# Norms of the HGRN and mLSTM heads: sums on one row per head, spread over the partitions by a product

## Chip, core and metric

The kernel runs on one NeuronCore of a Trainium2 chip. The metric is the device time of one execution in microseconds, the median over several runs. The kernel before has a median of 2506.62 us.

## What is computed

A decoder trunk of two layers over 256 prompt tokens and 64 sampled tokens (8 sequences of 8), 320 columns in all. Each layer mixes tokens by an HGRN branch (8 heads of width 128) and an mLSTM branch (4 heads of width 256), merges both with gates, and is followed by a feed-forward part: dense in layer 0, eight experts in layer 1. The change touches only the two norms of the heads:

```python
def rms_norm_heads(x, g):
    return x * lax.rsqrt(jnp.mean(x * x, -1, keepdims=True) + EPS) * g

def layer_norm_heads(x, g):
    xc = x - jnp.mean(x, -1, keepdims=True)
    return xc * lax.rsqrt(jnp.mean(xc * xc, -1, keepdims=True) + EPS) * g
...
    o_a = rms_norm_heads(o_a, a_norm_g.reshape(A_HEADS, A_DV)) * jax.nn.silu(ag.astype(f32)).reshape(bsz, seq, A_HEADS, A_DV)
    y_a = o_a.reshape(bsz, seq, A_WIDTH_V).astype(x.dtype) @ w_pa
...
    h_b = jax.nn.sigmoid(bo.astype(f32)).reshape(bsz, seq, B_HEADS, B_DH) * layer_norm_heads(h_b, b_norm_g.reshape(B_HEADS, B_DH))
    y_b = h_b.reshape(bsz, seq, B_WIDTH).astype(x.dtype) @ w_pb
    merged = jax.nn.sigmoid(ga) * y_a + jax.nn.sigmoid(gb) * y_b
```

## The kernel before

Activations lie with the width on the partitions and the 320 tokens on the free axis. Every engine's program is written out by hand in Python order; an engine waits on counting semaphores of the others. Projections multiply a weight unit of 1 MB with the activations, each in a high and a rest part of type fp32r: three products for each of 8 slices, so 24 matmuls of 320 columns for one output of 128 rows (`project`, lines 513 to 515), 8 such outputs for one weight matrix. A unit is loaded by SyncE into a ring of four places (line 2289), ScalarE copies its high part (`unit_high`, line 1085), VectorE makes the rest (`unit_rest`, line 1549). There are three homes for the high parts, so the split of a unit waits for TensorE to be done with the unit three before it.

The eight PSUM banks are dealt out by name: "G" has banks 0 and 1, "L" 2 to 4, "M" 5 and 6, "S" bank 7. `claim` takes the next bank of a group in turn and lets TensorE wait until its last user has been read.

Stretches of one layer's mixer that matter here, in TensorE's order:

- The sums of squares of the HGRN heads, "rms": ScalarE squares the outputs `oA` (line 1416), and `head_sums` (line 675) multiplies each head's squares with a matrix of ones, so that the sum stands on all 128 partitions. Each head takes a bank of "M", and ScalarE takes the square root of it (line 1419) before the bank is free.
- The sampled loop, `sampled_mlstm`, 8 steps of one sequence each. A step has 8 products with the stored state (line 798), then 4 pairs of products for the new state, one pair for each head in a bank of "M" (line 807). VectorE adds each to the state (line 2088); SyncE stores the new state (line 2296) and loads the next unit in its ring place. Within each step VectorE also norms one HGRN head (`hgrn_norm`: reciprocal, line 2070, two products, lines 2072 and 2075) and makes the rest of the head before (`hgrn_rest`, line 2079); ScalarE makes the high part of the head (line 1425). POOL starts the loop once the last "rms" is done.
- After it, `inter_turned` (line 817) turns the state products, which ScalarE has copied out of PSUM (line 1432), and two transposes (lines 824 and 825) make rows. Then the projections "pa", "ga", "bo", "gb", "pb", "wo" follow, with the mLSTM heads' means ("muB") after "pa" and their variances ("varB") after "ga".
- "varB" is again `head_sums`: four heads, two slices each, with the ones matrix, into the two banks of "M"; ScalarE takes the roots (line 1460) after the sigmoids and the split of the last "ga" outputs. VectorE takes the reciprocal of all four heads (line 2130), multiplies 8 slices (line 2133), and goes on to the rests that the "bo" outputs call for (`next_rest("bo", i, m)`). Then it multiplies with the gate (line 2140), once "bo" is complete.

An fp32 matmul stands in the trace as two rows (two passes); an fp32r matmul is one row.

Of the kernel before, what the change touches and what calls it, by code (L numbers as in the profile page):

```python
# [6 lines left out]
P = 128  # L7
# [173 lines left out]
def build(nc, I, O, table):  # L181
    ctx = ExitStack()
    with ctx:
# [23 lines left out]
        def place(n):  # L207
            a = cursor[0]
            cursor[0] += n
            return a  # L210
# [82 lines left out]
        rsA = view(a_x + 4 * H, KC, T)  # L293
# [38 lines left out]
        rsB = view(a_x, HB, T)  # L332
# [77 lines left out]
        lbt = view(place(KC), KC)  # L410
        yrow = view(a_v, 3, D)
# [90 lines left out]
        def _(pe):  # L502
# [284 lines left out]
            def sampled_mlstm(l):  # L787

                inter = [claim(pe, "L", l, "interB", i) for i in range(2)]
                for b in range(DB):  # L790
# [10 lines left out]
                    mm.then_inc(*pe_s.done("interB", l, b))  # L801
                    pe.wait_ge(*po_s.at("kmB", l, b))
# [186 lines left out]
            for l in range(DEPTH):  # L989
# [76 lines left out]
        def _(act):  # L1066
# [236 lines left out]
            for l in range(DEPTH):  # L1303
# [113 lines left out]
                for h in range(HA):  # L1417
                    act.wait_ge(*pe_s.at("rms", l, h))
                    nc.scalar.activation(rsA[:, h, :], of(l, "rms", h)[:, 0:T], ACT.Sqrt, bias=eps, scale=1.0 / P)\
                        .then_inc(*free(ac_s, l, "rms", h))  # L1420
                table[("act", "rsA", l)] = ac_s.count
# [36 lines left out]
                for h in range(HB):  # L1458
                    act.wait_ge(*pe_s.at("varB", l, h))
                    nc.scalar.activation(rsB[:, h, :], of(l, "varB", h)[:, 0:T], ACT.Sqrt, bias=eps, scale=1.0 / 256)\  # L1460
                        .then_inc(*free(ac_s, l, "varB", h))
                table[("act", "rsB", l)] = ac_s.count
# [41 lines left out]
        def _(dve):  # L1504
# [344 lines left out]
            for l in range(DEPTH):  # L1849
# [232 lines left out]
                for b in range(DB):  # L2082
                    c0 = unit_at(l, "C", b)[0].rearrange("p (h v) -> p h v", h=HB)
                    dve.wait_ge(*pe_s.at("interB", l, b))
                    for h in range(HB):
                        dve.wait_ge(*pe_s.at("dC", l, b, h))
                        c = c0[:, h, :]
                        nc.vector.scalar_tensor_tensor(c, c, decB[:, h, b:b + 1], of(l, "dC", b, h), ALU.mult, ALU.add)\
                            .then_inc(*free(dv_s, l, "dC", b, h))
                    table[("dve", "newC", l, b)] = dv_s.count  # L2090
                    if b == 0:
                        dve.wait_ge(*ac_s.at("rsA", l))
                        dve.wait_ge(*ac_s.at("silu g", l))
                    hgrn_norm(b)
                    if b > 0:
                        hgrn_rest(b - 1)
# [32 lines left out]
                dve.wait_ge(*ac_s.at("rsB", l))  # L2129
                nc.vector.reciprocal(rsB, rsB).then_inc(*dv_s.done())  # L2130
                settle()
                for c in range(KC):
                    nc.vector.scalar_tensor_tensor(hB[:, c, :], rsB[:, c // 2, :], col("bn", l, c), hB[:, c, :],
                                                   ALU.mult, ALU.mult).then_inc(*dv_s.done())
                settle()
                for i in range(2):
                    for m in range(4):
                        next_rest("bo", i, m)
                dve.wait_ge(*ac_s.at("bo", l))
# [54 lines left out]
        def _(pool):  # L2194
            nc.gpsimd.memset(ident, 0.0).then_inc(*po_s.done())
            nc.gpsimd.memset(ones, 1.0).then_inc(*po_s.done())
            nc.gpsimd.memset(eps, EPS).then_inc(*po_s.done())
            nc.gpsimd.memset(keep, 1.0).then_inc(*po_s.done())
# [3 lines left out]
                                    pattern=[[-1, P]], channel_multiplier=1).then_inc(*po_s.done())  # L2202
            for dst, v in ((keep, 0.0), (drop, NEG)):
# [4 lines left out]
            for l in range(DEPTH):  # L2208
# [29 lines left out]
                pool.wait_ge(*pe_s.at("rms", l, HA - 1))  # L2238
# [213 lines left out]
```

## Time and profile before

| | |
|---|---|
| median of 3 runs | 2506.62 us (2504.64 to 2511.58) |
| the profiled execution | 2505.04 us |
| its span, first to last instruction | 2503.3 us |
| TensorE busy | 2325.5 us, 93% of the span |
| VectorE, ScalarE, POOL busy | 1607.0, 1153.9, 119.6 us |
| mean granted TensorE clock | 0.961 |
| layer 0: rms to the end of "gb" | 406 to 614 us |
| layer 1: rms to the end of "gb" | 1331 to 1543 us |

The span is the time between the first and the last instruction on the core; the execution's own time is 1.7 us longer. A timeline row gives start, duration, engine, line, operation, result and operands, the count, and in brackets the idle time before with what ended it. The stretches table gives for each stretch its length, the busy time of each engine with its number of instructions, and the granted TensorE clock (1.00 is 2.4 GHz, 0.50 is 1.2 GHz).

### The profile page before, as it was taken

Reading aid. Unit: us, or ns where it says so; the run is one execution under the profiler, and the core shown is the slowest. Engines: PE = TensorE matmul, PEld = TensorE weight load, DVE = VectorE, ACT = ScalarE, POOL = GpSimd, SP = SyncE. Lnnn points to the kernel's source line nnn. Section 1 sums busy time; section 2 is a strip of 40 time slices with the busy share of each in tenths; the row PEclk is TensorE's granted clock in tenths of the full one; section 3 lists DMA queues with packets and bytes.
Section 4 is the critical chain, followed back from the end, with each engine's and each line's share of the span. In section 5 each row is a group of like instructions: output and inputs, shape, how many; then the busy total and the mean of one; then the engine's idle time right before and its main releaser. Section 6 shows DMA issues by size and latency. Waiting matters only on the chain.

```text
span 2503.3 us, 31442 instructions
## 1 busy us (share of the span) xinstructions
PE 2325.5 (93%) x13220; PEld 2036.5 (81%) x13220; DVE 1607.0 (64%) x1814; ACT 1153.9 (46%) x1154; POOL 119.6 (5%) x99
## 2 busy tenths in 40 slices
PE   7899999999889998889999899889999999999996
PEld 6788776789889997878866789778888888888884
DVE  5755645745554425755646655468988979889893
ACT  4443221234243325343221243356766767767673
POOL 1000022100000000000203000000000000000000
PEclk9999999999999998999889999989999999999998
DMA  5222342734434442223333634469988999989980
GB/s 163 68 89 94 97 141 71 230 117 152 152 101 154 141 128 81 72 89 106 117 96 114 214 103 150 169 227 329 363 327 324 367 324 368 330 321 365 330 325 22
DMA packets 312717, 471.14 MB, mean 188 GB/s; under 512 B 15082, under 2 KB 189434, under 8 KB 312568
## 3 DMA queue, kind: packets, MB, share of 16 engines
q1 hardware_dynamic: 312476, 469.04, 54.5%
q8 instruction: 107, 1.75, 0.3%
q14 instruction: 42, 0.34, 0.0%
q10 hardware_dynamic: 92, 0.00, 0.0%
HBM read 439.10 MB, written 29.92 MB: 187 GB/s over the span
## 4 chain that ended last, share of the span: by engine, by line
PE 49%; DVE 4%; ACT 2%; DMA 1%; issue 1%; DVEq 0%; SPq 0%; POOL 0%; ACTq 0%; POOLq 0%
PE bank L507 10%; PE bank L509 10%; PE bank L508 10%; PE bank L513 3%; PE bank L514 3%; PE bank L515 3%; PE bank L857 2%; PE bank L798 1%; PE bank L833 1%; PE bank L906 1%; PE bank L807 1%; DMA out_c_sample<-weights 1%; PE bank L675 1%; PE bank L665 1%; PE bank L702 0%
## 5 line engine op out<-in xcount | busy, mean ns | idle before, releaser
L1703 DVE TENSOR_TENSOR unit_rest<-weights,unit_high 128x2048 fp32r<-128x2048 f32 x198 | 452.1, 2289 | 85.2 <-ACT unit_high L1208 84.7
L1208 ACT ACTIVATE unit_high<-weights 128x2048 fp32r<-128x2048 f32 x198 | 379.3, 1919 | 159.0 <-PE bank L509 153.7
L1549 DVE TENSOR_TENSOR mixer_rest<-weights,mixer_high 128x2048 fp32r<-128x2048 f32 x96 | 219.6, 2289 | 240.0 <-ACT mixer_high L1085 240.0
L513 PE MATMUL bank<-tokens_in_high,mixer_high 128*128 128x320 f32 x896 | 286.3, 320 | 8.2 <-DVE tokens_in_rest L2186 6.4
L507 PE MATMUL bank<-unit_high,tokens_high 128*128 128x512 f32 (+1 forms) x768 | 290.7, 379 | 2.0 <-DVE tokens_rest L1709 2.0
L509 PE MATMUL bank<-unit_high,tokens_rest 128*128 128x512 f32 (+1 forms) x768 | 287.0, 374 | 0.0
L508 PE MATMUL bank<-unit_rest,tokens_high 128*128 128x512 f32 (+1 forms) x768 | 286.5, 373 | 0.0
L514 PE MATMUL bank<-tokens_in_rest,mixer_high 128*128 128x320 f32 x896 | 281.9, 315 | 0.0
L515 PE MATMUL bank<-tokens_in_high,mixer_rest 128*128 128x320 f32 x896 | 280.8, 313 | 0.0
L1085 ACT ACTIVATE mixer_high<-weights 128x2048 fp32r<-128x2048 f32 x96 | 183.0, 1907 | 113.4 <-PE bank L515 41.2
L513 PEld LDWEIGHTS bank<-tokens_in_high,mixer_high 128*128 128x128 f32 x896 | 174.0, 194 | 9.5 <-DVE tokens_in_rest L2186 6.9
L514 PEld LDWEIGHTS bank<-tokens_in_rest,mixer_high 128*128 128x128 f32 x896 | 172.5, 192 | 0.6 <-issue 0.4
L515 PEld LDWEIGHTS bank<-tokens_in_high,mixer_rest 128*128 128x128 f32 x896 | 172.3, 192 | 0.0
L1703 DVE TENSOR_TENSOR unit_rest<-arena,unit_high 128x2048 fp32r<-128x2048 f32 x66 | 150.9, 2290 | 29.5 <-ACT unit_high L1208 29.2
L509 PEld LDWEIGHTS bank<-unit_high,tokens_rest 128*128 128x128 f32 x768 | 145.1, 189 | 25.8
L507 PEld LDWEIGHTS bank<-unit_high,tokens_high 128*128 128x128 f32 x768 | 145.2, 189 | 25.3 <-DVE tokens_rest L1709 2.1
L508 PEld LDWEIGHTS bank<-unit_rest,tokens_high 128*128 128x128 f32 x768 | 145.2, 189 | 23.5
L1208 ACT ACTIVATE unit_high<-arena 128x2048 fp32r<-128x2048 f32 x66 | 126.6, 1920 | 52.3 <-PE bank L509 52.3
L507 PE MATMUL bank<-unit_high,hidden_high 128*128 128x512 f32 x352 | 137.3, 390 | 1.1 <-DVE hidden_rest L1727 1.1
L509 PE MATMUL bank<-unit_high,hidden_rest 128*128 128x512 f32 x352 | 137.2, 390 | 0.0
L508 PE MATMUL bank<-unit_rest,hidden_high 128*128 128x512 f32 x352 | 137.2, 390 | 0.0
L1070 ACT ACTIVATE arena<-bank 128x320 f32<-128x320 f32 (+2 forms) x72 | 35.3, 490 | 218.7 <-PE bank L515 133.2
(399 smaller groups left out, 4619.6 us busy)
## 6 DMA issues: line engine op xcount, KB each, us to landing
weights<-in_w_in SPq DMA_DIRECT2D x72, 1024.0 KB, 5.0
weights<-in_w_ex_gate SPq DMA_DIRECT2D x67, 1024.0 KB, 6.4
weights<-in_w_ex_up SPq DMA_DIRECT2D x66, 1024.0 KB, 6.3
weights<-in_w_ex_down SPq DMA_DIRECT2D x65, 1024.0 KB, 6.7
arena<-in_w_ex_down SPq DMA_DIRECT2D x23, 1024.0 KB, 6.7
arena<-in_w_ex_up SPq DMA_DIRECT2D x22, 1024.0 KB, 6.2
arena<-in_w_ex_gate SPq DMA_DIRECT2D x21, 1024.0 KB, 6.6
weights<-in_state_mlstm_c SPq DMA_DIRECT2D x16, 1024.0 KB, 6.0
```

The lines of the kernel that those rows point to most:

```text
L507: nc.tensor.matmul(out, xh, wh, start=start, stop=False)
L508: nc.tensor.matmul(out, xh, wl, start=False, stop=False)
L509: return nc.tensor.matmul(out, xl, wh, start=False, stop=stop)
L513: nc.tensor.matmul(out, wh, xh, start=start, stop=False)
L514: nc.tensor.matmul(out, wh, xl, start=False, stop=False)
L515: return nc.tensor.matmul(out, wl, xh, start=False, stop=stop)
L857: nc.tensor.matmul(bank[5 + k // 4][:, chunk(k % 4)], xtk[:, t, chunk(k)], selm[x % 2][:, t, :], start=t == 0, stop=t == 2)
L1070: nc.scalar.activation(dst, of(l, name, i, m)[0:rows, 0:cols], ACT.Copy)\
L1085: nc.scalar.activation(split_at_home(l, *u)[0], place_, ACT.Copy).then_inc(*ac_s.done("unit high", l, *u))
L1208: nc.scalar.activation(high[n % MOE_SPLIT], raw[n % MOE_RAW], ACT.Copy).then_inc(mo_high, 1)
L1549: nc.vector.tensor_tensor(wl, unit_at(l, *u)[0], wh, ALU.subtract).then_inc(*dv_s.done("unit rest", l, *u))
L1703: nc.vector.tensor_tensor(rest[n % MOE_SPLIT], raw[n % MOE_RAW], high[n % MOE_SPLIT], ALU.subtract)\
```

## The change

The sums of squares no longer go to all partitions. `head_rows` multiplies the squares with an 8-column (or 4-column) window of `one_of`, a matrix of zeros with one column of ones, so that head h's sum lands on row h of one bank; all heads accumulate in that bank. ScalarE takes one square root of 8 rows (or 4 rows), VectorE one reciprocal of them. `head_spread` then multiplies the rows with a one-hot column of the identity, repeated 128 times, so that row h stands on all partitions of a bank, and VectorE's product reads it there. `rms` thus takes one bank of "M" in place of eight claims, `varB` one in place of four; the spreads of the HGRN heads use "G", those of the mLSTM heads "M".

```diff
+            def head_rows(l, name, src, n, each, *ready):
+                pe.wait_ge(*ac_s.at(*ready))
+                out = claim(pe, "M", l, name)[0:n, 0:T]
+                for h in range(n):
+                    for c in range(each):
+                        mm = nc.tensor.matmul(out, one_of[:, 7 - h:7 - h + n], src[:, each * h + c, :],
+                                              start=h == 0 and c == 0, stop=h == n - 1 and c == each - 1)
+                mm.then_inc(*pe_s.done(name, l))
+
+            def head_spread(l, name, src, n, h, pool):
+                pe.wait_ge(*dv_s.at(name, l))
+                out = claim(pe, pool, l, name, h)
+                nc.tensor.matmul(out[:, 0:T], ident[0:n, h:h + 1].broadcast_to([n, P]), src, start=True, stop=True)\
+                    .then_inc(*pe_s.done(name, l, h))
...
                     mm.then_inc(*pe_s.done("interB", l, b))
+                    if b > 0:
+                        head_spread(l, "rsA", rsA, HA, b - 1, "G")
                     pe.wait_ge(*po_s.at("kmB", l, b))
...
-                head_sums(l, "rms", sqA, HA, 1, ac_s, "sqA", l)
+                head_rows(l, "rms", sqA, HA, 1, "sqA", l)
                 sampled_mlstm(l)
+                for h in (HA - 1,):
+                    head_spread(l, "rsA", rsA, HA, h, "G")
                 inter_turned(l)
...
-                head_sums(l, "varB", sqB, HB, 2, ac_s, "sqB", l)
+                head_rows(l, "varB", sqB, HB, 2, "sqB", l)
                 project_all("bo", xh, xl)
+                for h in range(HB):
+                    head_spread(l, "rsB", rsB, HB, h, "M")
                 project_all("gb", xh, xl)
...
-                    nc.vector.reciprocal(rsA[:, h, :], rsA[:, h, :]).then_inc(*dv_s.done())
-                    settle()
-                    nc.vector.scalar_tensor_tensor(oA[:, h, :], rsA[:, h, :], col("an", l, h), oA[:, h, :],
+                    dve.wait_ge(*pe_s.at("rsA", l, h))
+                    nc.vector.scalar_tensor_tensor(oA[:, h, :], of(l, "rsA", h)[:, 0:T], col("an", l, h), oA[:, h, :],
...
                     if b == 0:
-                        dve.wait_ge(*ac_s.at("rsA", l))
+                        dve.wait_ge(*ac_s.at("free", l, "rms"))
+                        nc.vector.reciprocal(rsA, rsA).then_inc(*dv_s.done("rsA", l))
                         dve.wait_ge(*ac_s.at("silu g", l))
-                    hgrn_norm(b)
-                    if b > 0:
-                        hgrn_rest(b - 1)
+                    else:
+                        hgrn_norm(b - 1)
+                    if b > 1:
+                        hgrn_rest(b - 2)
+                hgrn_norm(HA - 1)
+                hgrn_rest(HA - 2)
                 unit_rest(l, FIRST_HALF)
...
-                dve.wait_ge(*ac_s.at("rsB", l))
-                nc.vector.reciprocal(rsB, rsB).then_inc(*dv_s.done())
-                settle()
-                for c in range(KC):
-                    nc.vector.scalar_tensor_tensor(hB[:, c, :], rsB[:, c // 2, :], col("bn", l, c), hB[:, c, :],
-                                                   ALU.mult, ALU.mult).then_inc(*dv_s.done())
-                settle()
+                dve.wait_ge(*ac_s.at("free", l, "varB"))
+                nc.vector.reciprocal(rsB, rsB).then_inc(*dv_s.done("rsB", l))
                 for i in range(2):
                     for m in range(4):
                         next_rest("bo", i, m)
+                for c in range(KC):
+                    dve.wait_ge(*pe_s.at("rsB", l, c // 2))
+                    ins = nc.vector.scalar_tensor_tensor(hB[:, c, :], of(l, "rsB", c // 2)[:, 0:T], col("bn", l, c), hB[:, c, :],
+                                                         ALU.mult, ALU.mult)
+                    ins.then_inc(*(free(dv_s, l, "rsB", c // 2) if c % 2 else dv_s.done()))
```

On ScalarE the eight (four) roots become one each. POOL fills `one_of` with two memsets at the start, and waits for the one "rms" signal before the loop.

The order of instructions shows where the spreads stand. TensorE at the end of the sampled loop, before:

```order
L798 MATMUL bank<-weights,arena 64x256 x8
L807 MATMUL bank<-arena 128x256 x8
L817 MATMUL bank<-arena 128x64 x8
L824 MATMUL bank<-arena 64x128
L825 MATMUL bank<-arena 8x128
L513 MATMUL bank<-hgrn_out_high,mixer_high_57 128x320
```

and now, where line 693 is the product of `head_spread`, 816 and 827 are the former 798 and 807, 837 is the former 817:

```order
L816 MATMUL bank<-weights,arena 64x256 x8
L693 MATMUL bank<-arena 128x320
L827 MATMUL bank<-arena 128x256 x8
L693 MATMUL bank<-arena 128x320
L837 MATMUL bank<-arena 128x64 x8
L844 MATMUL bank<-arena 64x128
L845 MATMUL bank<-arena 8x128
L514 MATMUL bank<-hgrn_out_high,mixer_high_57 128x320
```

One spread has come between the two groups of a step, in steps 1 to 7, and one more behind the loop. TensorE at the border of "bo" (mixer_high_60) and "gb" (mixer_high_57), now:

```order
L514 MATMUL bank<-tokens_in_high,mixer_high_60 128x320
L515 MATMUL bank<-tokens_in_rest,mixer_high_60 128x320
L516 MATMUL bank<-tokens_in_high,mixer_rest_54 128x320
L693 MATMUL bank<-arena 128x320 x4
L514 MATMUL bank<-tokens_in_high,mixer_high_57 128x320
L515 MATMUL bank<-tokens_in_rest,mixer_high_57 128x320
L516 MATMUL bank<-tokens_in_high,mixer_rest_51 128x320
```

Before, the first three rows and the last three stood next to each other (as lines 513 to 515); the four spreads have come between them. VectorE from the last rest that "ga" calls for to the gate product, before:

```order
L1549 TENSOR_TENSOR mixer_rest_53<-weights,mixer_high_58 128x2048
L2130 RECIPROCAL arena<-arena 128x1280
L2133 SCALAR_TENSOR_TENSOR arena<-arena 128x320 x8
L1549 TENSOR_TENSOR mixer_rest_54<-weights,mixer_high_60 128x2048
L1549 TENSOR_TENSOR mixer_rest_51<-weights,mixer_high_57 128x2048
L1549 TENSOR_TENSOR mixer_rest_52<-weights,mixer_high_58 128x2048
L1549 TENSOR_TENSOR mixer_rest_53<-weights,mixer_high_60 128x2048
L2140 TENSOR_TENSOR arena<-arena 128x2560
```

and now:

```order
L1569 TENSOR_TENSOR mixer_rest_53<-weights,mixer_high_58 128x2048
L2153 RECIPROCAL arena<-arena 4x320
L1569 TENSOR_TENSOR mixer_rest_54<-weights,mixer_high_60 128x2048
L1569 TENSOR_TENSOR mixer_rest_51<-weights,mixer_high_57 128x2048
L1569 TENSOR_TENSOR mixer_rest_52<-weights,mixer_high_58 128x2048
L1569 TENSOR_TENSOR mixer_rest_53<-weights,mixer_high_60 128x2048
L2159 SCALAR_TENSOR_TENSOR arena<-bank,arena 128x320 x8
L2164 TENSOR_TENSOR arena<-arena 128x2560
```

The eight products have moved behind the four rests, and they read a bank.

## Rows read from the trace of the kernel before

**Rows 1.** The page: busy time of each engine, its share of the span.

```profile
PE 2325.5 (93%) x13220; PEld 2036.5 (81%) x13220; DVE 1607.0 (64%) x1814; ACT 1153.9 (46%) x1154; POOL 119.6 (5%) x99
```

**Rows 2.** Stretches: length, PE, PEld, DVE, ACT, POOL busy, clock, DMA, GB/s.

```profile
406.25:410.50 4.25, 4.25 (x8) 2.40 (x9) 0.00 (x0) 2.83 (x4) 0.00 (x0) 0.50 0.00 0
413.90:474.75 60.85, 60.09 (x256) 39.78 (x256) 47.48 (x58) 6.45 (x11) 25.37 (x22) 1.00 0.62 203
481.44:486.40 4.96, 4.96 (x19) 4.96 (x20) 3.15 (x3) 0.00 (x0) 0.00 (x0) 0.51 0.88 245
486.40:499.20 12.80, 11.83 (x80) 11.37 (x79) 5.94 (x6) 3.93 (x3) 0.00 (x0) 1.00 0.69 233
549.05:557.10 8.05, 6.04 (x20) 3.96 (x19) 2.79 (x2) 5.18 (x7) 0.00 (x0) 0.84 0.40 131
557.10:585.40 28.30, 28.30 (x192) 28.30 (x191) 18.82 (x12) 10.09 (x12) 0.00 (x0) 0.98 0.35 112
1417.78:1421.50 3.72, 3.72 (x15) 3.72 (x16) 0.25 (x1) 0.00 (x0) 0.00 (x0) 0.55 1.04 350
```

**Rows 3.** Timeline of TensorE, from the mLSTM heads to "gb", both layers.

```profile
382.60 0.80 PE L718 MATMUL bank<-arena 4*128 4x320 f32 x2
383.25 0.84 PE L721 MATMUL bank<-arena 4*128 4x392 f32 x2
...
406.25 7.48 PE L675 MATMUL bank<-arena 128*128 128x320 f32 x16 [2.99 <-ACT arena L1416]
...
474.75 2.00 PE L817 MATMUL bank<-arena 64*128 64x64 f32 x16
...
481.44 0.63 PE L513 MATMUL bank<-hgrn_out_high,mixer_high 128*128 128x320 f32 x1 [4.36 <-DVE mixer_rest L1549]
...
491.73 0.38 PE L513 MATMUL bank<-hgrn_out_high,mixer_high 128*128 128x320 f32 x1 [0.79 <-DVE arena L2116]
...
553.38 3.49 PE L675 MATMUL bank<-arena 128*128 128x320 f32 x8 [2.01 <-ACT arena L1460]
...
585.45 0.31 PE L513 MATMUL bank<-tokens_in_high,mixer_high 128*128 128x320 f32 x1
...
1417.78 0.39 PE L513 MATMUL bank<-hgrn_out_high,mixer_high 128*128 128x320 f32 x1 [1.80 <-DVE arena L2116]
```

**Rows 4.** Timeline of VectorE: the loop's end, and around the end of "bo".

```profile
475.53 2.15 DVE L2070 RECIPROCAL arena<-arena 128x320 f32<-128x320 f32 x1
...
479.11 2.28 DVE L1549 TENSOR_TENSOR mixer_rest<-weights,mixer_high 128x2048 fp32r<-128x2048 f32 x1
...
565.66 3.79 DVE L2133 SCALAR_TENSOR_TENSOR arena<-arena 128x320 f32<-128x320 f32 x8
...
587.92 2.29 DVE L1549 TENSOR_TENSOR mixer_rest<-weights,mixer_high 128x2048 fp32r<-128x2048 f32 x1 [4.76 <-ACT mixer_high L1085]
590.13 2.82 DVE L2140 TENSOR_TENSOR arena<-arena 128x2560 f32<-128x2560 f32 x1
```

**Rows 5.** Timeline of ScalarE: the loop's end, the end of "bo", layer 1's loads.

```profile
471.64 1.89 ACT L1085 ACTIVATE mixer_high<-weights 128x2048 fp32r<-128x2048 f32 x1
473.44 1.05 ACT L1432 ACTIVATE arena<-bank 64x512 f32<-64x512 f32 x2
...
478.82 0.47 ACT L1425 ACTIVATE hgrn_out_high<-arena 128x320 fp32r<-128x320 f32 x1 [1.27 <-DVE arena L2075]
...
585.65 0.44 ACT L1467 ACTIVATE arena<-bank 128x320 f32<-128x320 f32 x1 [3.09 <-PE bank L515]
...
1413.00 1.91 ACT L1085 ACTIVATE mixer_high<-weights 128x2048 fp32r<-128x2048 f32 x1 [6.83 <-DMA weights<-in_w_pa]
...
1421.59 1.91 ACT L1085 ACTIVATE mixer_high<-weights 128x2048 fp32r<-128x2048 f32 x1 [6.68 <-DMA weights<-in_w_pa]
```

**Rows 6.** Groups of VectorE by shape, 280 to 420 us: busy, mean ns, idle.

```profile
L1912 DVE RECIPROCAL arena<-arena 4x320 f32<-4x320 f32 x1 | 2.1, 2141 | 1.0 <-ACT arena L1362 1.0
L2036 DVE SCALAR_TENSOR_TENSOR arena<-bank,arena 128x320 f32<-128x320 f32 x4 | 2.0, 492 | 16.8 <-PE bank L760 16.8
```

More of the change, by code:

```diff
@@ L292, in build @@
         eb = [view(a_x + 4 * H + i * (T + NS + DB), T + NS + DB) for i in range(2)]
-        rsA = view(a_x + 4 * H, KC, T)
+        rsA = view(a_x + 4 * H, T, rows=HA)
         oAh = rounded("hgrn_out_high", a_x + 2 * D, KC, T)
@@ L331, in build @@
         sqB = view(a_u, KC, T)
-        rsB = view(a_x, HB, T)
+        rsB = view(a_x, T, rows=HB)
         boS = view(a_x + 2 * H, KC, T)
@@ L410, in build @@
         lbt = view(place(KC), KC)
+        one_of = view(place(15), 15)
         yrow = view(a_v, 3, D)
@@ L1416, in _ @@
                 nc.scalar.activation(sqA, oA, ACT.Square).then_inc(*ac_s.done("sqA", l))
[L1417 to L1421, printed above, removed]
+                act.wait_ge(*pe_s.at("rms", l))
+                nc.scalar.activation(rsA, of(l, "rms")[0:HA, 0:T], ACT.Sqrt, bias=eps[0:HA, :], scale=1.0 / P)\
+                    .then_inc(*free(ac_s, l, "rms"))
                 def hgrn_high(h):
@@ L1457, in _ @@
                         next_high(l, "ga", i, m)
[L1458 to L1462, printed above, removed]
+                act.wait_ge(*pe_s.at("varB", l))
+                nc.scalar.activation(rsB, of(l, "varB")[0:HB, 0:T], ACT.Sqrt, bias=eps[0:HB, :], scale=1.0 / 256)\
+                    .then_inc(*free(ac_s, l, "varB"))
                 for name, dst in (("bo", boS), ("gb", gbS)):
@@ L2068, in hgrn_norm @@
                 def hgrn_norm(h):
-                    nc.vector.reciprocal(rsA[:, h, :], rsA[:, h, :]).then_inc(*dv_s.done())
-                    settle()
-                    nc.vector.scalar_tensor_tensor(oA[:, h, :], rsA[:, h, :], col("an", l, h), oA[:, h, :],
-                                                   ALU.mult, ALU.mult).then_inc(*dv_s.done())
+                    dve.wait_ge(*pe_s.at("rsA", l, h))
+                    nc.vector.scalar_tensor_tensor(oA[:, h, :], of(l, "rsA", h)[:, 0:T], col("an", l, h), oA[:, h, :],
+                                                   ALU.mult, ALU.mult).then_inc(*free(dv_s, l, "rsA", h))
                     settle()
@@ L2128, in _ @@
                     next_rest("ga", m // 4, m % 4)
-                dve.wait_ge(*ac_s.at("rsB", l))
-                nc.vector.reciprocal(rsB, rsB).then_inc(*dv_s.done())
-                settle()
-                for c in range(KC):
-                    nc.vector.scalar_tensor_tensor(hB[:, c, :], rsB[:, c // 2, :], col("bn", l, c), hB[:, c, :],
-                                                   ALU.mult, ALU.mult).then_inc(*dv_s.done())
-                settle()
+                dve.wait_ge(*ac_s.at("free", l, "varB"))
+                nc.vector.reciprocal(rsB, rsB).then_inc(*dv_s.done("rsB", l))
                 for i in range(2):
@@ L2138, in _ @@
                         next_rest("bo", i, m)
+                for c in range(KC):
[3 more added lines that the diff above has]
+                    ins.then_inc(*(free(dv_s, l, "rsB", c // 2) if c % 2 else dv_s.done()))
+                settle()
                 dve.wait_ge(*ac_s.at("bo", l))
@@ L2197, in _ @@
             nc.gpsimd.memset(eps, EPS).then_inc(*po_s.done())
+            nc.gpsimd.memset(one_of, 0.0).then_inc(*po_s.done())
             nc.gpsimd.memset(keep, 1.0).then_inc(*po_s.done())
@@ L2202, in _ @@
                                     pattern=[[-1, P]], channel_multiplier=1).then_inc(*po_s.done())
+            nc.gpsimd.memset(one_of[:, 7:8], 1.0).then_inc(*po_s.done())
             for dst, v in ((keep, 0.0), (drop, NEG)):
@@ L2237, in _ @@
                 pool.wait_ge(*dv_s.at("ktB", l, HB - 1, 2))
-                pool.wait_ge(*pe_s.at("rms", l, HA - 1))
+                pool.wait_ge(*pe_s.at("rms", l))
                 for b in range(DB):
```

## The prediction

> **What bounds the kernel now.** I read the page's shares first, then the stretches around the two norms, then the timelines of TensorE, VectorE and ScalarE in them. TensorE is busy 93% of the span and VectorE 64% [rows 1]: what the change takes from VectorE and ScalarE counts only where TensorE waits for it. The reader should see three places in rows 2 and 3.
>
> First, "rms" (from 406.25): TensorE had been idle 2.99 us, and the granted clock of the next 4.25 us is 0.50, its lower level of 1.2 GHz; eight rows fill these 4.25 us, so 0.53 us a row at that level, and half, 0.267, at 2.4 GHz. The loop starts at 413.90, 7.65 us after the first sum.
>
> Second, the sampled loop: 60.85 us for 8 steps, 60.09 of them busy on TensorE, clock 1.00. It is TensorE's loop; VectorE, with its reciprocals, has 47.48 us of work and fits beside it.
>
> Third, "varB": 8.05 us [rows 2] for 16 rows that need 16 x 0.267 = 4.27. The other time is a wait of 2.01 us for the roots, which must empty a bank, and the lower clock after it [rows 3]. "bo" then runs 28.30 us without a gap and "gb" follows at 585.45 at once. The eight products with the norm (3.79 us, from 565.66) and the long reciprocal ahead of them lie beside "bo": nobody waits for them [rows 4].
>
> **The change part by part, layer 0.** An operation on 8 or 4 rows is not shorter than on 128: the reciprocal of 4 x 320 took 2.14 us [rows 6], that of 128 x 320 2.15 [rows 4]. What is saved is instructions, on engines with room. The sums are no cheaper either, 8 and 8 products of 320 columns as before; only the bank traffic between them goes.
>
> *rms.* The first four heads keep the lower clock, 4.25 us; the other four need 8 x 0.267 = 2.13, with nothing to wait for. With 0.2 us to POOL the loop starts 6.6 us after the first sum instead of 7.65: 1.05 us gained.
>
> *The loop.* A spread is a product of 320 columns, two rows, 0.53 us at the upper clock. Upper bound 0.65, from the spread that the kernel has already, with 4 rows, whose successor starts 0.65 us after it [rows 3]; lower bound 0.53, as the columns must pass. I take 0.53, because these spreads stand between other products and wait for nothing: the reciprocal is done (2.15 us behind a step's last state update) while the next step's 8 products run. Seven stand in the loop: +3.73. So the loop ends 3.73 - 1.05 = 2.7 us later, at 477.4, and VectorE's last state update at 475.5 + 2.7 = 478.2 [rows 2, 4].
>
> *Behind the loop.* Head 6 is now normed behind step 7, and ScalarE, in whose program the split of the first "pa" unit and the copies for the turned products stand behind head 6, waits for it. Before, these ran inside the loop, at 471.64 and 473.44 [rows 5]. Now: 478.2, two VectorE products and the signal 1.1 (478.82 less 475.53 is 3.3, of which the reciprocal is 2.15), head's high part 0.4, split 1.8, the first copy 0.5, so the turned products start at 482.1; they take 2.0 us [rows 3], the two transposes 0.4. "pa" starts at 484.6 where it started at 481.44. The rest of its first unit (2.3 us behind the split) is ready by 483.9: ScalarE's order, not the weights, ends this wait. The delay is 3.2 us. Of it come back 0.79, a wait for VectorE at 491.73 that a later "pa" no longer meets, and some of the lower clock: "pa" now runs 4.96 us at 0.51 [rows 2]; the turned products will take the first 2.4 us of that stretch, so "pa" loses 1.25 us less. Layer 0 keeps 3.2 - 0.79 - 1.25 = 1.1 us.
>
> In layer 1 the loads decide: TensorE waits 1.80 us at 1417.78 and then has a clock of 0.55 for 3.72 us [rows 2, 3], because ScalarE got the third "pa" unit only at 1413.00 and the fourth at 1421.59, both times released by the transfer [rows 5]. These transfers queue behind the state stores, which the slower loop doesn't bring forward or back by much. The split of the fourth unit (1.91 + 2.29) and a copy end near 1426.3, before and after. I put layer 1 at 0. Sum of this part: +1.1.
>
> *varB.* One bank, no wait: 4.27 us at the upper clock, as the 28.30 of "ga" and "bo" around it. "bo" at full speed is 192 rows of 0.1467 us, 28.17 (28.30 with the clock of 0.98 that its stretch has). From 549.05 to the end of "bo" it was 36.40; it becomes 32.44: 3.96 us gained in each layer.
>
> *The spreads behind "bo".* Here the change adds a wait. Call the end of "bo" E (585.45). Spreads 0 and 1 have their banks, and are done at E + 1.07. Spread 2 needs the bank of spread 0, that is, VectorE's products 0 and 1. These stand behind four rests, and the last of them splits a unit whose home is free only when TensorE has finished "bo": ScalarE's sigmoid starts at 585.65, its split behind that, VectorE's rest at 587.92, and the next thing on VectorE at 590.13 [rows 4, 5], E + 4.68. Two products at 3.79 / 8 = 0.47, and a signal: spread 2 starts at E + 5.7. TensorE has then been idle 4.6 us. After 4.36 us of idleness the clock was 0.51 for 4.96 us, after 2.99 us 0.50 for 4.25, after 1.80 us 0.55 for 3.72 [rows 2, 3]. So I take the lower level for 4.9 us: spread 2 1.07, spread 3 (its products end by E + 6.6) 1.07, "gb" from E + 7.8, the first 2.8 us of it at half speed, 1.4 lost. "gb" stands 9.2 us behind its former place. Queued behind the waiting spread on TensorE is all of "gb", "pb" and "wo"; VectorE's gate product then comes 4 us into "gb", sooner than before (it began 4.7 us into it), so that causes no second wait.
>
> Net for this part 9.2 - 3.96 = +5.25 in each layer, +10.5 for both. If the clock did not fall: spread 2 0.53, spread 3 waits until E + 6.65, "gb" at E + 7.2, net +3.2. At worst, spreads of 0.65 (1.3 at the lower clock): +5.75.
>
> The Trainium skill (VectorE: DVE Perf Modes, the section on the TRN2 errata) gives VectorE a fixed 120 cycles for an operand in PSUM and 58 in SBUF, which would make each moved product about 0.065 us longer, an estimate from that page, and by it the sum 0.5 us more. The trace does not bear that out: such a product out of a bank took 0.492 us [rows 6], where those out of SBUF follow each other every 0.47 [rows 4], 0.02 apart, and the sum stays as it is.
>
> *Nothing takes the delay back.* "pb", "wo" and the feed-forward part take weights that are fetched and split when TensorE frees a place, so they move with it. The two memsets at the start lie ahead of the first transfer's landing.
>
> **Sum.** 1.1 + 10.5 = +11.6 us on an execution of 2505.04: 2516.6. The median of the runs shown, 2506.62, is 1.6 above the profiled one, two of three are near it; I say 2517.
>
> **Rivals.**
> A, the forecast, +9 to +13: chance 0.60.
>
> B, the clock does not fall in the new wait. Place: before spread 2, in each layer. Price: 2 x (5.25 - 3.2) = 4.1 us, so 11.6 - 4.1 = +7.5, and with the clock up in layer 0's turned products and "pa" another 0.5 to 1 less: +6.6, 2511.6, which is not slower by the bound below. It decides if a stretch of 4.6 us without a product leaves the clock up; one of 0.79 us at 491.73 did (the stretch around it has a clock of 1.00), the longer ones above did not [rows 2, 3]. Chance 0.15.
>
> C, the stretch behind the loop costs its whole 3.2 us and more: spreads at 0.65 (1 us a layer), the lower clock for the whole of 4.96 us in "pa" (1.25 a layer), and layer 1's loads no sooner. Then 3.4 + 1.2 in this part in place of 1.1, with 11.5 in the other: +16, 2521. For it speaks that TensorE does wait twice there; against it that layer 1 is held by loads, which hide such a delay. Chance 0.20.
>
> D, the loads come sooner. A step of 8.1 us in place of 7.6 lets a store land before the next load is issued; layer 1's wait of 1.80 and its slow 3.72 us (1.7 lost) vanish while "pa" itself is hardly late: -3, so +8.5, 2513.5. Chance 0.04; 0.01 is left for more of the same.
>
> That the change doesn't thin out the work is not in doubt: eight reciprocals become one. That this was on the path would have to show as VectorE's wait in the loop, and TensorE's 60.09 of 60.85 speaks against it.
>
> **How the numbers follow.** About 0.3% of the time, 7.5 us, is what a measurement can tell from no change; slower means over 2514.1, faster under 2499.1. A lies above the bound but for 0.03 at its low end, C wholly: slower 0.77. B, D and that end of A: same 0.22. Faster has the last 0.01. The range goes from B's low end (two layers at +3.2 and 1 us gained elsewhere, +5.4: 2510.4), less 1.4 for the spread of the runs, 2509, to C's 2521 with the 1.6 by which the median lies over the profiled execution, 2523.
>
> **What would show it.** Right: spreads 0 and 1 at once behind "bo", then some 4.6 us without a product, ended by VectorE's product with the norm, and a clock near 0.5 behind it; "varB" in 4.3 us without a gap; a loop of some 64.6 us; the turned products ended by ScalarE's copies, "pa" 3 us later relative to the first sum of rms. Wrong: a "gb" that follows "bo" within 2 us, a loop that keeps its 60.85 us, or a "pa" in layer 1 that starts its third output without waiting and ends more than 2 us sooner.

## The result, and the profile after

| | before | after |
|---|---|---|
| median | 2507.15 us (4 runs) | 2526.66 us (2526.24 to 2527.16, 4 runs) |
| ratio | | 1.0084, 95% interval 1.0071 to 1.0097 |
| profiled execution, its span | 2505.04, 2503.3 us | 2527.16, 2525.4 us |

The kernel is slower by 19.5 us. The sign is as forecast, the size is not: 2517 was forecast, and 2526.66 lies above the range of 2509 to 2523. First the page of the kernel after, busy time of each engine:

```profile
PE 2348.5 (93%) x13268; PEld 2043.0 (81%) x13268; DVE 1565.8 (62%) x1800; ACT 1143.4 (45%) x1134; POOL 118.3 (5%) x101
```

Against [rows 1], VectorE lost 41 us of work and ScalarE 10, and TensorE gained 23: the relief fell on engines with room. The stretches of the kernel after that answer to [rows 2] (length, PE, PEld, DVE, ACT, POOL busy, clock, DMA, GB/s):

```profile
404.59:412.02 7.43, 6.89 (x17) 1.82 (x17) 0.00 (x0) 1.76 (x2) 0.38 (x2) 0.67 0.00 0
412.02:477.63 65.61, 65.20 (x270) 41.78 (x271) 32.94 (x49) 2.83 (x7) 24.64 (x21) 1.00 0.65 218
...
482.31:486.20 3.89, 3.89 (x19) 3.69 (x19) 1.97 (x2) 0.43 (x1) 0.00 (x0) 0.50 0.31 100
486.20:491.10 4.90, 4.90 (x20) 4.90 (x19) 2.91 (x3) 4.38 (x5) 0.00 (x0) 0.50 0.43 151
554.29:558.69 4.40, 4.40 (x18) 1.31 (x17) 2.52 (x2) 3.52 (x3) 0.00 (x0) 1.00 0.73 237
558.69:587.06 28.37, 28.37 (x194) 28.18 (x193) 9.28 (x5) 10.28 (x12) 0.00 (x0) 1.00 0.35 112
587.06:595.18 8.12, 3.73 (x9) 1.77 (x8) 5.08 (x7) 2.24 (x2) 0.00 (x0) 0.71 0.41 131
595.18:600.67 5.49, 5.49 (x21) 5.49 (x21) 3.89 (x4) 0.00 (x0) 0.00 (x0) 0.50 0.00 0
```

The reader sees the loop at 65.61 us where it was some 60.5 (the first product of the loop to the first turned one), "varB" in 4.40 without a gap, and three stretches at 0.50: the turned products, the first 4.90 us of "pa", and the first 5.49 us of "gb". TensorE's timeline of the kernel after, as [rows 3]:

```profile
404.59 6.88 PE L685 MATMUL bank<-arena 128*8 128x320 f32 x16 [2.99 <-ACT arena L1440]
...
419.56 3.67 PE L816 MATMUL bank<-weights,arena 128*64 128x256 f32 x16
423.16 0.80 PE L693 MATMUL bank<-arena 8*128 8x320 f32 x2
423.89 4.06 PE L827 MATMUL bank<-arena 128*128 128x256 f32 x16
...
431.48 0.80 PE L693 MATMUL bank<-arena 8*128 8x320 f32 x2
...
439.77 0.53 PE L693 MATMUL bank<-arena 8*128 8x320 f32 x1
...
482.31 3.67 PE L837 MATMUL bank<-arena 64*128 64x64 f32 x16 [3.88 <-ACT arena L1454]
...
587.06 1.34 PE L693 MATMUL bank<-arena 4*128 4x320 f32 x4
592.79 2.47 PE L693 MATMUL bank<-arena 4*128 4x320 f32 x4 [4.39 <-DVE arena L2159]
595.18 0.64 PE L514 MATMUL bank<-tokens_in_high,mixer_high 128*128 128x320 f32 x1
```

A spread begins at 423.16 and the next product at 423.89: 0.73 us. A later step is 8.29 us (439.77 less 431.48; the view ends inside that last spread), where before it was 7.56 (60.47 / 8), which is 0.73 again. Behind "bo" two spreads run at once, then TensorE waits for VectorE's products, as VectorE's timeline of the kernel after shows; the rest ahead of them is the one that [rows 4] has at 587.92:

```profile
589.43 2.29 DVE L1569 TENSOR_TENSOR mixer_rest<-weights,mixer_high 128x2048 fp32r<-128x2048 f32 x1 [4.75 <-ACT mixer_high L1109]
591.64 1.92 DVE L2159 SCALAR_TENSOR_TENSOR arena<-bank,arena 128x320 f32<-128x320 f32 x4
```

Where the time went, by TensorE's first product of each stretch in the two profiled executions (the "ga" to "pb" stretch holds "varB", "bo", the spreads and "gb"):

| us | layer 0 before, after | | layer 1 before, after | |
|---|---|---|---|---|
| rms to "pa" | 75.19, 81.61 | +6.42 | 75.19, 81.60 | +6.41 |
| "pa" | 31.90, 30.60 | -1.30 | 34.02, 30.61 | -3.41 |
| "muB" | 7.30, 8.99 | +1.69 | 8.79, 8.98 | +0.19 |
| "ga" to "pb" | 92.98, 100.12 | +7.14 | 93.02, 100.12 | +7.10 |
| sum | | +13.95 | | +10.29 |

Together 24.2; the stretches that the change doesn't touch took 2.1 us less in this execution.

### The profile page after: what moved, and what is told of

The parts are those of the page before. It is cut to its first block, busy times and chain, and to the rows that moved or that the text cites. A ratio compares the mean times of both kernels' runs of the same rounds, so it can differ in the third digit from the quotient of the medians.

```text
span 2525.4 us, 31528 instructions
## 1 busy us (share of the span) xinstructions
PE 2348.5 (93%) x13268; PEld 2043.0 (81%) x13268; DVE 1565.8 (62%) x1800; ACT 1143.4 (45%) x1134; POOL 118.3 (5%) x101
## 4 chain that ended last, share of the span: by engine, by line
PE 50%; DVE 3%; ACT 2%; issue 1%; DVEq 0%; POOL 0%; ACTq 0%; POOLq 0%
PE bank L508 10%; PE bank L510 10%; PE bank L509 10%; PE bank L514 3%; PE bank L515 3%; PE bank L516 3%; PE bank L877 2%; PE bank L816 1%; PE bank L827 1%; PE bank L853 1%; PE bank L926 1%; PE bank L666 1%; PE bank L720 0%; PE bank L685 0%; PE bank L657 0%
```

## The experiments

Each ratio is to the kernel before on the same chip, with its 95% interval. "By stretches" means TensorE's time from the first sum of rms to "pb", in layer 0 and in layer 1: 207.37 and 211.02 before, 221.32 and 221.31 after.

**Four banks for the spreads behind "bo".**

```diff
-                    head_spread(l, "rsB", rsB, HB, h, "M")
+                    head_spread(l, "rsB", rsB, HB, h, "M" if h < 2 else "L")
```

> The changed kernel with one difference: the spreads of mLSTM heads 2 and 3 claim banks of "L" in place of the two of "M", so that none of the four waits for a bank. Theory (the wait behind "bo" is the bank of spread 0, and the clock falls because of that wait): the four spreads follow "bo" at once in 2.1 to 2.9 us without a gap, "gb" starts 2.1 to 2.9 us behind "bo" where it starts 8.1 us behind it in the changed kernel, and at the granted clock of 1.00; the 5.2 to 6 us and the 2.7 us lost to 5.49 us at 0.50 come back in each layer, 2 x 8 = 16 us: about 2510.5, between 2509 and 2513. Rival (VectorE's products are late themselves, and "gb" only meets the wait later, at its own banks of "L"): the wait stands at the third or fourth output of "gb" and the time stays above 2518.

Measured: 2514.90 us, 1.0028 (1.0018 to 1.0037), above the 2513 that the expectation allowed; by stretches 214.63 and 214.61, 6.7 less in each layer. Stretches of this kernel, the spreads and "gb":

```profile
586.57:588.92 2.35, 2.35 (x10) 1.41 (x9) 0.00 (x0) 2.23 (x2) 0.00 (x0) 1.00 0.44 104
588.92:590.10 1.18, 1.18 (x8) 1.18 (x8) 1.15 (x1) 0.00 (x0) 0.00 (x0) 0.93 1.08 375
590.10:593.30 3.20, 3.20 (x13) 3.20 (x13) 3.20 (x6) 0.00 (x0) 0.00 (x0) 0.50 0.32 113
```

The bank was the wait, and the wait did not reappear at another place. But the clock fell to 0.50 in "gb" all the same, though TensorE had not stood still: the theory held for the wait, and for the clock only in part.

**Each half by itself.** First the mLSTM half undone, then the HGRN half; in the undone half stands the code of before. Only TensorE's first line is shown; its spreads go, and the other engines' lines of that half go back too:

```diff
-                head_rows(l, "varB", sqB, HB, 2, "sqB", l)
+                head_sums(l, "varB", sqB, HB, 2, ac_s, "sqB", l)
```

```diff
-                head_rows(l, "rms", sqA, HA, 1, "sqA", l)
+                head_sums(l, "rms", sqA, HA, 1, ac_s, "sqA", l)
```

> The changed kernel with its mLSTM half undone ("varB" with the ones matrix, four roots, one long reciprocal, products out of SBUF, as before); the HGRN half stays changed. Theory by the two traces: the mLSTM half costs +7.0 us in each layer (3.63 gained at "varB", 10.68 lost behind "bo"), so the time is 2526.7 - 14 = about 2512.5, 5 to 6 us slower than before, from a loop of 65.6 us in place of 60.85. By the prediction's own sum the HGRN half costs 1.1 us: 2508.3. Rival (the loads of layer 1 follow the gate stage, and both halves hide behind each other): under 2507 or over 2518.

> The changed kernel with its HGRN half undone (eight sums with the ones matrix, eight roots, a reciprocal in each step of the loop, as before); the mLSTM half stays changed. Theory (the two halves are separate): what the HGRN half alone did not cost, 19.5 - 8.8 = 10.7 us by the medians, 14 by the stretches of the profiles: ratio to before 1.004 to 1.0057, between 2517 and 2522 where before has 2507 to 2508; "varB" in 4.4 us, the wait behind "bo" and the half clock in "gb" as in the changed kernel. The prediction's sum for this half was +10.5. Rival (a delay by one half hides part of the other's): under 2513 or over 2525.

Measured: HGRN half alone 2517.09 us, 1.0038 (1.0024 to 1.0053), 8.8 us over before where 5 to 6 were expected, by stretches +6.83 and +3.17; mLSTM half alone 2523.99 us, 1.0054 (1.0039 to 1.0069), by stretches +13.81 and +4.72. The ratios add up to 1.0092 beside 1.0084 for both, as two separate costs would. The mLSTM half has the price the prediction gave it (+10.5) within its interval of 10 to 17 us; the HGRN half costs 6 to 13 us where the prediction had 1.1. The two layers differ because of the loads: "pa" took 36.75 and 32.55 us in the kernel with the HGRN half undone. In layer 0 it had this wait, for a copy that stands on VectorE behind the rest of a late unit; in the kernel before the same wait was 0.79 and 1.80 us in the two layers [rows 3]:

```profile
492.20 0.60 PE L514 MATMUL bank<-hgrn_out_high,mixer_high 128*128 128x320 f32 x1 [3.71 <-DVE arena L2134]
```

In every kernel with the longer loop "pa" took 29.7 to 30.6 us in both layers, and TensorE waited for no late unit. The loads themselves come sooner there, as SyncE's timeline at the end of layer 1's loop shows, before and in the kernel after:

```profile
1406.51 0.38 SPq L2289 DMA_DIRECT2D weights<-in_w_pa  x1
1406.94 0.58 SPq L2296 DMA_DIRECT2D out_c_sample<-weights  x1
1416.61 0.38 SPq L2289 DMA_DIRECT2D weights<-in_w_pa  x1
```

```profile
1417.19 0.37 SPq L2322 DMA_DIRECT2D out_c_sample<-weights  x1
1422.82 0.38 SPq L2315 DMA_DIRECT2D weights<-in_w_pa  x1
```

Before, SyncE is late: the loop's last store goes out 0.4 us behind a load, and the next load, of the fourth "pa" unit, follows 9.7 us after the store. In the kernel after the store goes out by itself, and the load follows in 5.6. From the first sum of rms (1331.33 and 1343.27 in layer 1) to this load it is 85.3 us before and 79.6 after. Why a store beside a load takes longer was not tried.

**ScalarE's order behind the loop.**

```diff
-                for h in range(HA - 1):
+                for h in range(HA - 2):
                     hgrn_high(h)
                 unit_high(l, FIRST_HALF)
...
                     nc.scalar.activation(interS[:, i, :], of(l, "interB", i)[0:NS, :], ACT.Copy)\
                         .then_inc(*free(ac_s, l, "interB", i))
+                hgrn_high(HA - 2)
```

> The changed kernel with one difference in ScalarE's program: the split of the first "pa" unit and the copies for the turned products stand ahead of the high part of HGRN head 6, not behind it. Theory (the 3.88 us in which TensorE waits behind the loop are ScalarE's order): the turned products follow the last spread within 1 us at the upper clock and "pa" starts 4 to 6 us sooner against the loop's end in layer 0; in layer 1 the loads may take some of it back. 2526.7 - 4 to 2526.7 - 10: 2517 to 2523. Rival (the head's rest or the weights decide when "pa" can start, and the wait only moves behind the turned products): the same time within 2 us, with a wait of 3 us or more before the first "pa" product.

Measured: 2520.81 us, 1.0052 (1.0037 to 1.0066); by stretches 218.01 and 217.99, 3.3 less in each layer. TensorE's timeline of this kernel:

```profile
476.53 0.80 PE L693 MATMUL bank<-arena 8*128 8x320 f32 x2
477.26 2.00 PE L837 MATMUL bank<-arena 64*128 64x64 f32 x16
...
482.43 0.63 PE L514 MATMUL bank<-hgrn_out_high,mixer_high 128*128 128x320 f32 x1 [2.83 <-DVE mixer_rest L1570]
```

The turned products follow at once, in 2.00 us in place of 3.67, at the upper clock. Part of the wait moves behind them, now for VectorE's rest: both expectations were half right.

**Each spread in the loop issued twice.**

```diff
-                        head_spread(l, "rsA", rsA, HA, b - 1, "G")
+                        head_spread(l, "rsA", rsA, HA, b - 1, "G", 2)
```

> The changed kernel with each of the seven HGRN spreads inside the loop issued twice, the second time onto the same bank with the same result. Measures what one such product costs by itself. Theory 1 (a product of 8 x 320 costs 0.73 us wherever it stands): a step grows from 8.29 to 9.02 us, the loop from 65.6 to 70.7, the time by 2 x 5.1 = 10.2 us, less what layer 1 hides. Theory 2 (the columns cost 0.53 and the other 0.2 is paid once, where the products change to another bank or operand): a step of 8.82 us, the loop 69.3, +7.4 us. Rival (the step has grown for another reason, such as VectorE's reads of the banks or a later state product): the loop stays within 1 us of 65.6.

Measured: 2535.97 us, 1.0110 (1.0093 to 1.0126). TensorE's timeline of this kernel:

```profile
422.26 1.34 PE L694 MATMUL bank<-arena 8*128 8x320 f32 x4
423.53 4.07 PE L828 MATMUL bank<-arena 128*128 128x256 f32 x16
427.52 3.67 PE L817 MATMUL bank<-weights,arena 128*64 128x256 f32 x16
431.12 1.34 PE L694 MATMUL bank<-arena 8*128 8x320 f32 x4
...
439.95 0.53 PE L694 MATMUL bank<-arena 8*128 8x320 f32 x1
```

A step is 8.83 us (439.95 less 431.12) in place of 8.29, so the second product costs 0.54, and the loop up to the last spread takes 69.38 us: theory 2. The second product costs the 0.53 of the prediction; the other 0.19 us of the first is paid once, at the change-over.

**The kernel before with four banks in "muB" and "varB".**

```diff
-                    out = claim(pe, "M", l, name, h)
+                    out = claim(pe, "M" if h < 2 or n > HB else "L", l, name, h)
```

> The kernel before with one difference: in "muB" and "varB" heads 2 and 3 take banks of "L" in place of a second turn on the two banks of "M". Theory (the only thing that the change gained in its mLSTM half is the bank wait inside "varB" and the lower clock behind it): the eight "varB" products run in 4.3 to 4.4 us without a gap where they took 8.05, as in the changed kernel, but without spreads: 3.7 us a layer. "muB" loses its 2.97 us wait and the lower clock behind that too: 7.3 and 8.8 us become 4.3 to 5, 3 to 4.5 us a layer. 2508 - 2 x 3.7 - 7.5 = about 2493; between 2490 and 2498. Rival (the wait only moves: the first outputs of "ga" or "bo" then wait for the same roots or subtractions, since their banks of "L" are the ones taken): the waits stand one product later and the time stays above 2503.

Measured: 2494.91 us, 0.9942 (0.9929 to 0.9956). The two stretches in layer 0 of this kernel:

```profile
515.77:519.83 4.06, 4.06 (x18) 2.87 (x17) 2.35 (x2) 1.91 (x1) 0.00 (x0) 1.00 0.65 200
548.68:552.74 4.06, 4.06 (x18) 2.87 (x17) 2.09 (x2) 3.83 (x4) 0.00 (x0) 1.00 0.66 207
```

What the mLSTM half gained at "varB" was this wait and the clock behind it, and they go without any spread.

**Both repairs of the changed kernel together** (the first and the third experiment).

> The changed kernel with both repairs, the banks of the spreads behind "bo" and ScalarE's order behind the loop. Theory (the two costs are separate, in different stretches): the gains of the two repairs by the traces add up, 6.7 + 3.3 us in each layer, 20 us: 2506.5, between 2503 and 2510, within 0.3% of before; what stays is the longer loop against the shorter "varB". Rival (the loads of layer 1 or one shared wait give part back): above 2512.

Measured: 2510.55 us, 1.0004 (0.9996 to 1.0013); by stretches 211.43 and 211.42, 9.9 us less in each layer: 6.7 + 3.3, as expected. With its two delays repaired the change is worth nothing either way; the time itself is a little above the expected 2510, with before at 2510.20 on this chip.

**Full rows for the spreads behind "bo"**, with four banks, and then with the two banks of the change:

```diff
+        rsB_all = view(a_x, T)
...
-                    head_spread(l, "rsB", rsB, HB, h, "M")
+                    head_spread(l, "rsB", rsB_all, P, h, "M" if h < 2 else "L")
```

> The changed kernel with the four banks for the spreads behind "bo", and these four products read all 128 partitions (a one-hot column of the whole identity times 128 rows, of which only 4 hold norms) in place of 4. Same columns, same results, more rows at work. With four banks alone the granted clock fell to 0.50 about 1 us into "gb" although nothing had waited, and "gb" took 29.81 us in place of 28.17. Theory (the few rows at work in the spreads lowered the clock): "gb" follows at 1.00 and takes 28.2 us, 1.6 us less in each layer: 3.3 us under the four-bank kernel, about 0.13%. Rival (it is the fp32 passes or the break between products, not the rows): the same 0.50 stretch in "gb", the same time as with four banks alone.

> The changed kernel with one difference: the four spreads behind "bo" read all 128 partitions; they keep the two banks of "M", and so the wait of 4.4 us before the third. Tells what of the lower clock in "gb" the wait makes and what the few rows. In the changed kernel spreads 2 and 3 run at 0.50 and "gb" stays at 0.50 for 5.49 us more. Prediction's rule (the lower level lasts 4.9 us from the first product behind the wait, and any product counts): 5.5 us of "gb" at 0.50 become about 2.8, 1.4 us less in each layer. Theory (the wait alone lowers the clock, and only products with few rows delay its return): 2.4 to 3.3 us of "gb" at 0.50, and the spreads' change-over shorter, together 1.2 to 2 us a layer, 2.5 to 4 us in all: a ratio 0.001 to 0.0016 under the changed kernel's 1.0084. Rival (the rows matter only where nothing waits): "gb" runs 5 us or more at 0.50 as in the changed kernel, the same time within 1 us.

Measured with four banks: 2517.48 us, 1.0033 (1.0020 to 1.0045); "gb" in 28.41 us at 1.00, the spreads in 1.91 in place of 2.35, by stretches 1.9 less in each layer than with 4 rows. With two banks: 2530.63 us, 1.0087 (1.0060 to 1.0113), by stretches 219.64 and 219.60, 1.7 less than the changed kernel. Stretches of the two-bank kernel, spreads 2 and 3, and "gb":

```profile
592.04:593.85 1.81, 1.80 (x4) 1.17 (x5) 1.14 (x3) 0.00 (x0) 0.00 (x0) 0.50 0.00 0
593.85:596.63 2.78, 2.78 (x11) 2.58 (x10) 2.69 (x5) 0.00 (x0) 0.00 (x0) 0.52 0.03 6
596.63:624.00 27.37, 27.37 (x189) 27.37 (x188) 11.44 (x5) 10.90 (x12) 0.00 (x0) 1.00 0.34 116
```

So the wait lowers the clock by itself. Without a wait the rows decide: with four banks the clock fell in "gb" after 4 rows in both layers, and after 128 rows in neither. Behind the wait, "gb" has 2.78 us at the lower level after 128 rows and 5.49 after 4, but the rows are not all of that. Of the eight stretches with 4 rows behind this wait, in four kernels, seven left 5.2 to 5.7 us and one 3.12, in layer 1 of the kernel with the HGRN half undone:

```profile
1520.47:1528.60 8.13, 3.73 (x10) 1.77 (x9) 5.09 (x7) 2.23 (x2) 0.00 (x0) 0.77 0.42 129
1528.60:1531.72 3.12, 3.12 (x13) 3.12 (x13) 3.03 (x4) 0.00 (x0) 0.00 (x0) 0.50 0.00 0
```

There the clock fell later in the wait (a mean of 0.77 in the spreads' stretch, 0.71 in the kernel after). How much of the 2.7 us between 2.78 and 5.49 is the rows', and how much the moment of the fall, these runs do not settle. In the whole time neither gain can be seen: in the profiled executions the stretches without an edit took 3.7 and 6.1 us more than in the kernels compared, and the gains are 3.9 and 3.4 us (last section).

**Full rows in the loop too**, for all eight spreads of the HGRN heads (one line shown), with the full rows and four banks behind "bo" of the run before.

```diff
-                        head_spread(l, "rsA", rsA, HA, b - 1, "G")
+                        head_spread(l, "rsA", rsA_all, P, b - 1, "G")
```

> The kernel of the run with full rows behind "bo", with the eight HGRN spreads reading all 128 partitions too. Same columns, same results. With 8 rows such a spread costs a step of the loop 0.73 us, and a second one of the same kind behind it 0.55. Behind "bo" four spreads of 4 rows took 2.35 us and of 128 rows 1.91. Theory (the few rows themselves cost time where the products change over): the step falls from 8.29 to 8.1 us, the loop from 65.6 to about 64.2, 1.4 us in each layer, and the turned products and "pa" stay as they are: 2.8 us under the run with full rows behind "bo" alone, 0.11%. Rival (the change of bank or operand costs the 0.2 us whatever the rows): the loop stays at 65.6.

Measured: 2507.58 us, 0.9991 (0.9982 to 1.0000), by stretches 208.63 and 208.64, 4.1 less in each layer than with full rows and four banks behind "bo" alone. TensorE's timeline:

```profile
421.96 0.80 PE L695 MATMUL bank<-arena 128*128 128x320 f32 x2
422.60 3.96 PE L829 MATMUL bank<-arena 128*128 128x256 f32 x16
426.49 3.67 PE L818 MATMUL bank<-weights,arena 128*64 128x256 f32 x16
430.09 0.80 PE L695 MATMUL bank<-arena 128*128 128x320 f32 x2
...
438.19 0.80 PE L695 MATMUL bank<-arena 128*128 128x320 f32 x2
```

A step is 8.10 us (438.19 less 430.09): a spread costs 0.54 over the 7.56 of before, not 0.73. The few rows cost the time at the change-over. Not expected: "pa" took 0.85 us less, with 3.29 us at the lower clock at its start in place of 4.90, and "muB" went from 8.99 to 7.30, with the clock up behind the same wait.

**A version that beats both**: the HGRN half of the change with ScalarE's order as above and `unit_rest(l, FIRST_HALF)` on VectorE moved ahead of head 6's norm, the mLSTM half as before, four banks in "muB" and "varB"; then the same with full rows for the HGRN spreads. Only VectorE's order is shown here.

```diff
                     else:
+                        if b == DB - 1:
+                            unit_rest(l, FIRST_HALF)
                         hgrn_norm(b - 1)
...
                 hgrn_rest(HA - 2)
-                unit_rest(l, FIRST_HALF)
```

> The HGRN half of the change, with ScalarE's split and copies ahead of head 6 and VectorE's rest of the first "pa" unit ahead of head 6's norm; the mLSTM half as before, with four banks for "muB" and "varB". Theory (all mixer delays behind the loop are order, and a later "pa" always meets its weights): from the first sum of rms to "pa" 76 to 77.5 us where the kernel before has 75.19, "pa" 28.5 to 30.3 where the kernels before and with four banks had 31.9 to 34.5, "muB" 4.06 and the rest 89.5: 2 to 5 us in each layer under the four-bank kernel, so 2485 to 2491, a ratio to before of 0.991 to 0.9935. Rival (an earlier "pa" meets the loads again): "pa" takes 32 us or more and the time is within 3 us of the four-bank kernel's 2494.9.

> The run before this one with the HGRN spreads reading all 128 partitions. Theory (few rows cost 0.2 us at each change-over): 1.4 us less in each layer's loop, 2.8 us under it. Rival (they do not): the same within 1 us.

Measured: 2491.14 us, 0.9924 (0.9910 to 0.9937), "pa" 76.7 us after rms and 30.4 long; with full rows 2486.89 us, 0.9909 (0.9893 to 0.9924), by stretches 199.26 and 199.22, 1.4 and 1.3 less in the two layers. The kernel before with four banks has 203.24 and 203.17, and the difference is "pa", 34.5 and 34.4 us there. In the last kernel "pa" starts 75.3 us after rms, as early as before, but not at the lower clock behind a wait of 4.4 us, and TensorE waits for no late unit: that the units are in time is not only that "pa" is later.

## Why the prediction was wrong

Two prices failed, and one path, that of the loads; the waits that the change adds stood where they were forecast.

- **"A spread ... 0.53 us at the upper clock. Upper bound 0.65."** This step failed. It measured 0.73, above the upper bound: 5.1 us in the loop of each layer, not 3.73. The 0.65 came from a product of 4 rows [rows 3] whose successor had 4 rows too. The doubled spread (0.54 for the second) and the full rows (0.54) show that 0.53 is the price of the columns, and that the change-over from full products to one of few rows and back costs the rest.
- **"I take the lower level for 4.9 us"** from the first product behind the wait, whatever the product. This step failed too. Behind "bo" the wait ended where forecast (spread 2 at E + 5.73, forecast 5.7) and "gb" began at E + 8.12 (7.8), but it had 5.49 us at 0.50, not 2.8, and the part cost 10.68 in place of 9.2. Behind the loop the turned products began 4.68 us after its end (4.7), and were to use up the slow stretch; they took 3.67 us, and "pa" then had a full 4.90 at 0.50. Where the spreads had full rows, 2.78 us were left, which is the forecast's number, but 4 rows once left 3.12: the rule is shown wrong for these small products, not shown right for full ones. Why the turned products, of 64 rows and 64 columns, didn't use it up was not tried.
- **"I put layer 1 at 0"**, because the transfers queue behind the state stores, "which the slower loop doesn't bring forward or back by much". This step failed as well. The loads came forward: that of the fourth "pa" unit is issued 85.3 us after the first sum of rms before and 79.6 after (the experiment with each half), because SyncE's next load follows a store sooner. This is the mechanism of rival D, which had a chance of 0.04. "pa" gave back 3.41 us, about the whole delay forecast; but the delay was 6.41.
- **rms**: 0.60 gained, not 1.05. The 16 rows took 6.88 us, not the 4.25 + 2.13 of the forecast: about two rows more at the lower level.
- **"varB"** gained 3.63 (forecast 3.96), as forecast without a gap.
- **"muB"** was not in the forecast: 1.69 more in layer 0. Its wait was there before, and the clock behind it was 1.00 in layer 0 and lower in layer 1 (a mean of 0.81) of the same execution; why is open.

In the sum, 24.2 us where 11.6 was forecast. Layer 0 has 3.2 more from rms to "pa", 0.7 less given back in "pa", 1.7 in "muB" and 1.9 in the mLSTM part. Layer 1 has 3.0 where 0 was forecast up to the end of "pa", 0.2 in "muB" and 1.9 in the mLSTM part. Rival C (2521) had these mechanisms, dearer spreads, the lower clock for the whole of 4.96 us in "pa" and a delay that layer 1 doesn't hide; it took too little for the spread, and for "gb".

## What to carry to other kernels

A small product put between large ones on a busy TensorE is priced by its change-over and by what it does to the clock, not by its columns: give it all 128 rows (zeros in the weights cost nothing here; what lies in the added rows must be finite, since zero times infinity is not zero) and its own bank. In the loop the full rows gave 2.7 us by stretches and 4.3 us of the whole time (the last two kernels); behind "bo" their gain is seen in its stretch alone. Before restructuring a computation to remove bank traffic, try more banks: one edited line in the kernel before gave 0.6%, where the change lost 0.8%. Where a consumer is moved behind others in an engine's program, look at what else stands behind it there: ScalarE's split and copies behind one late head cost 3.3 us a layer by order alone.

## What the runs showed of the hardware

A product's rows count. One with 8 rows of 320 columns lengthened a step of the loop by 0.73 us, with 128 rows by 0.54; from the first of the four behind "bo" to the first "gb" product it was 2.35 us with 4 rows, 1.91 with 128. The Trainium skill (TensorE: Matmul & The Clock Gate, section "Why this matters for your kernels") says that a single product of 32 rows takes the same time as one of 128. For the second of two equal products of 8 rows (0.54, as much as one of 128 rows) the runs agree; for one of 8 rows between products of 128 (0.73) they do not.

VectorE's product out of a bank took 0.48 us here (1.92 for 4), against 0.47 out of SBUF [rows 4]: the 0.065 us more that the prediction estimated from the Trainium skill (VectorE: DVE Perf Modes, the section on the TRN2 errata) is not seen.

Stretches that no edit touches are not equal between kernels: "wo" to the dense part 54.1 to 56.1 us over the fourteen kernels, "wo" to the experts 78.7 to 83.5, the experts to the end 853.4 to 856.3. They hold short products with waits between, and the granted clock differs at the same place, as in the router of the kernel after and of the one with four banks for the spreads:

```profile
1641.73:1647.73 6.00, 5.00 (x29) 4.03 (x29) 2.87 (x5) 3.94 (x8) 0.00 (x0) 0.72 0.00 0
```

```profile
1627.75:1633.75 6.00, 3.94 (x18) 3.30 (x19) 3.19 (x6) 3.93 (x8) 0.00 (x0) 0.50 0.00 0
```

An edit worth under 5 us is therefore read from its own stretch and not from the whole time. What sets the clock apart there was not tried.
